# Masked attentions: scaled query copies, and mask and row maximum in one VectorE pass per query block

**Profile.** One profiled execution on the slowest core, in us unless ns is written; L12 is line 12 of the kernel. 1 busy time (PEld: TensorE's weight loads), 2 busy tenths in 40 slices (PEclk: granted clock), 3 DMA queues, 4 the chain that ended last, 5 costly groups with the idle time before them and its releaser, 6 DMA issues.

```text
span 2309.6 us, 34030 instructions
## 1 busy us (share of the span) xinstructions
PE 2127.5 (92%) x13749; PEld 1926.2 (83%) x13749; DVE 1571.5 (68%) x2603; ACT 1181.4 (51%) x2031; POOL 92.2 (4%) x160
## 2 busy tenths in 40 slices
PE   7888999898899989899988898998988999989998
PEld 7767899797799978789977688997977998868997
DVE  4675777787576777577777747677465766765776
ACT  4444455483365554445544435554544555554554
POOL 3000000000000010000000000001000000000000
PEclk9999999998999999999989899999989999999999
DMA  9413666455366553356653246664604665424662
GB/s 283 135 55 112 180 191 182 140 164 165 97 203 192 176 153 118 112 180 192 181 162 110 88 130 194 191 190 126 201 28 146 196 188 182 150 74 130 197 184 93
DMA packets 436204, 356.23 MB, mean 154 GB/s; under 512 B 15858, under 2 KB 381686, under 8 KB 436048
## 3 DMA queue, kind: packets, MB, share of 16 engines
q1 hardware_dynamic: 429296, 332.49, 47.7%
q0 software_dynamic: 6752, 21.57, 2.7%
HBM read 352.97 MB, written 1.05 MB: 153 GB/s over the span
## 4 chain that ended last, share of the span: by engine, by line
PE 80%; DVE 12%; ACT 4%; issue 2%; POOL 1%; DMA 1%; SPq 0%; DVEq 0%; ACTq 0%
PE psum L491 20%; PE psum L493 20%; PE psum L492 20%; PE psum L903 14%; PE psum L809 2%; PE psum L796 2%; DVE stat L1674 1%; DVE w_lo L1408 1%; DVE xt_lo L1423 1%; DVE x_tok L1762 1%; PE psum L766 1%; DVE e L1669 1%; ACT w_hi L1021 1%; DVE n_tok L1740 1%; DVE small L1743 1%
## 5 line engine op out<-in xcount | busy, mean ns | idle before, releaser
L1408 DVE TENSOR_TENSOR w_lo<-w_raw,w_hi 128x1024 fp32r<-128x1024 f32 x639 | 751.4, 1224 | 205.6 <-ACT w_hi L1021 203.7
L491 PE MATMUL psum<-xt_hi,w_hi 128*128 128x256 f32 x2744 | 792.4, 289 | 24.8 <-DVE w_lo L1408 15.5
L492 PE MATMUL psum<-xt_lo,w_hi 128*128 128x256 f32 x2744 | 789.2, 288 | 0.0
L493 PE MATMUL psum<-xt_hi,w_lo 128*128 128x256 f32 x2744 | 788.8, 287 | 0.0
L1021 ACT CAST w_hi<-w_raw 128x1024 fp32r<-128x1024 f32 x639 | 645.9, 1049 | 107.0 <-PE psum L493 76.6
L491 PEld LDWEIGHTS psum<-xt_hi,w_hi 128*128 128x128 f32 x2744 | 540.7, 197 | 34.7 <-DVE xt_lo L1423 11.2
L492 PEld LDWEIGHTS psum<-xt_lo,w_hi 128*128 128x128 f32 x2744 | 540.7, 197 | 4.4
L493 PEld LDWEIGHTS psum<-xt_hi,w_lo 128*128 128x128 f32 x2744 | 539.5, 197 | 0.0
L1831 DVE SCALAR_TENSOR_TENSOR qt<-psum,par,qt 128x255 f32<-128x255 f32 (+1 forms) x528 | 218.1, 476 | 165.0 <-ACT qt L1327 164.9
L491 PE MATMUL psum<-w_hi,xt_hi 128*128 128x512 f32 (+4 forms) x700 | 255.6, 365 | 10.5 <-DVE xt_lo L1423 9.8
L493 PE MATMUL psum<-w_hi,xt_lo 128*128 128x512 f32 (+4 forms) x700 | 252.6, 361 | 0.0
(11 more groups left out here) (213 smaller groups left out, 1967.7 us busy)
## 6 DMA issues: line engine op xcount, KB each, us to landing
w_raw<-in_f_w_up_dram SPq DMA_DIRECT2D x176, 512.0 KB, 5.1
w_raw<-in_f_w_down_dram SPq DMA_DIRECT2D x88, 512.0 KB, 5.1
w_raw<-in_w_up_dram SPq DMA_DIRECT2D x88, 512.0 KB, 5.2
w_raw<-in_w_down_dram SPq DMA_DIRECT2D x44, 512.0 KB, 5.0
w_raw<-in_x_w_q_dram SPq DMA_DIRECT2D x32, 512.0 KB, 4.7
w_raw<-in_x_w_o_dram SPq DMA_DIRECT2D x32, 512.0 KB, 4.8
w_raw<-in_a_w_qkv_dram SPq DMA_DIRECT2D x24, 512.0 KB, 4.7
w_raw<-in_w_in_fox_dram SPq DMA_DIRECT2D x20, 512.0 KB, 4.7
```

The source lines that it names most:

```text
L491: self.eng.matmul(out, stat[0], mov[0], start=first, stop=False)
L492: self.eng.matmul(out, stat[0], mov[1], start=False, stop=False)
L493: return self.eng.matmul(out, stat[1], mov[0], start=False, stop=last)
L1408: self.up(self.eng.tensor_tensor(self.m.lo[:, s, :], self.m.raw[:, s, :], self.m.hi[:, s, :].bitcast(F32), ALU.subtract), "w_lo", u)
```

**Old kernel.**

| what | value |
|---|---|
| median of 3 runs | 2310.67 us (2309.27 to 2310.91) |
| the profiled execution's own time | 2310.89 us |
| its span | 2309.6 us |
| TensorE matmuls busy | 2127.5 us (92%) |
| VectorE busy | 1571.5 us (68%), 2603 instructions |
| ScalarE busy | 1181.4 us (51%) |
| 106 to 150 us (most of the first sliding attention): TensorE, VectorE, ScalarE busy | 28.45, 33.87, 24.07 us of 44 |

**Reference program.**

```python
sc = einsum(q, k) * scale          # [256 queries, 256 keys]
sc = where(valid, sc, -1e30)
m = max(sc, axis=-1)               # in the sliding attention also over the head's sink
e = exp(sc - m)
o = einsum(e / sum(e), v)
```

**Change tried.** Queries of the sliding, latent and dilated attentions are multiplied by the attention's scale when ScalarE copies them out of PSUM (an ACTIVATE with a scale in place of a COPY). In these attentions the pass of 384 columns and the two reductions of a head become two `tensor_tensor_reduce`, one for each query block (128 and 256 columns): each adds the mask to the scores, writes the sum to SBUF, and gives the row maximum. The wait between mask and maximum goes; a head's score bank is released after its second pass. The cut parts are the same edit at the other query copies.

```diff
-    def turn_tokens(self, what, dst, tiles, ks):
+    def turn_tokens(self, what, dst, tiles, ks, scale=None):
...
-            self.keep(self.copies(dst, self.m.pair(ks[j // 2])[:, 0:nt, :], j, nt), what + "_t", j)
+            self.keep(self.copies(dst, self.m.pair(ks[j // 2])[:, 0:nt, :], j, nt), what + "_t", j, scale=scale)
...
-            self.keep([(m.qt[:, 2 * g:2 * g + 2, :], m.pair(4 + g % 2))], "q", g)
+            self.keep([(m.qt[:, 2 * g:2 * g + 2, :], m.pair(4 + g % 2))], "q", g, scale=LATENT.scale)
...
@@ -1665,19 +1668,26 @@
                             ins = self.eng.scalar_tensor_tensor(
                                 e[:, keys[b]], src[:, keys[b]], csum[:, b * MIX_HEADS + h:b * MIX_HEADS + h + 1],
                                 m.mask[:, keys[b]], ALU.add, ALU.add)
+                        self.up(ins, "masked", self.tag, h)
+                        self.wait_ge("masked", self.tag, h)
+                        for b in range(TB):
+                            ins = self.eng.tensor_reduce(mx[:, TB * i + b:TB * i + b + 1], e[:, keys[b]], AX, ALU.max)
                     else:
-                        ins = self.eng.scalar_tensor_tensor(e[:, 0:width], src[:, 0:width], a.scale,
-                                                            m.mask[:, 0:width], ALU.mult, ALU.add)
-                    self.up(ins, "masked", self.tag, h)
-                    self.wait_ge("masked", self.tag, h)
-                    for b in range(TB):
-                        ins = self.eng.tensor_reduce(mx[:, TB * i + b:TB * i + b + 1], e[:, keys[b]], AX, ALU.max)
+
+                        for b in range(TB):
+                            ins = self.eng.tensor_tensor_reduce(
+                                e[:, keys[b]], src[:, keys[b]], m.mask[:, keys[b]], 1.0, LEAST, ALU.add, ALU.max,
+                                mx[:, TB * i + b:TB * i + b + 1])
+                        self.up(ins, "masked", self.tag, h)
                 else:
                     ins = self.eng.tensor_reduce(mx[:, TB * i:TB * i + TB],
                                                  src.rearrange("p (b n) -> p b n", b=TB), AX, ALU.max)
-            self.after(self.step(ins))
+            if a.mask and not a.decay:
+                self.wait_ge("masked", self.tag, a.heads_of(g)[-1])
+            else:
+                self.after(self.step(ins))
             if a.sink:
-                h0 = g * n
+                h0 = g * a.per * TB
                 self.after(self.step(self.eng.tensor_tensor(mx, mx, sink[:, h0:h0 + n], ALU.max)))
             ins = self.eng.tensor_scalar(nm, mx, -(1.0 if a.mask else a.scale), None, ALU.mult)
             if a.sink:
```

More of the change, by code:

```diff
@@ L32 @@
 UNIT = 1024
+LEAST = -3.0e38
 RING = 6
@@ L1102, in sliding_attention @@
         self.units_of(BANK)
-        self.turn_tokens("q0", m.qt[:, 0:4, :], 4, (2, 3))
+        self.turn_tokens("q0", m.qt[:, 0:4, :], 4, (2, 3), SLIDING.scale)
         self.project_tokens("v", 1, kw, lambda b: m.v[:, b, 0:kw])
-        self.turn_tokens("q1", m.qt[:, 4:8, :], 4, (0, 1))
+        self.turn_tokens("q1", m.qt[:, 4:8, :], 4, (0, 1), SLIDING.scale)
         self.attention(SLIDING)
@@ L1221, in latent_attention @@
             self.wait_ge("made", self.tag, "q", g)
-            self.keep([(m.qt[:, 2 * g:2 * g + 2, :], m.pair(4 + g % 2))], "q", g)
+            self.keep([(m.qt[:, 2 * g:2 * g + 2, :], m.pair(4 + g % 2))], "q", g, scale=LATENT.scale)
             if g == 2:
-                self.turn_tokens("qr", m.qrt, C_HEADS // 2, (0, 1))
+                self.turn_tokens("qr", m.qrt, C_HEADS // 2, (0, 1), LATENT.scale)
         self.attention(LATENT)
@@ L1394, in dilated_attention @@
             if j > 0:
-                self.turn_tokens(names[j - 1], dsts[j - 1], 4 if j % 2 else 2, (0, 1) if j % 2 else (2, 3))
+                self.turn_tokens(names[j - 1], dsts[j - 1], 4 if j % 2 else 2, (0, 1) if j % 2 else (2, 3),
+                                 DILATED.scale if j <= 2 else None)
         self.values_2()
```

**Forecast.** VectorE was taken to set the pace where the change acts, in a serial loop with the transposes behind it. Saving 0.33 us on each of 52 heads gives 17 us, so 2294 us was predicted, range 2287 to 2305 us.

**Outcome.** The kernel after takes 2283.67 us (median of 4 runs, 2282.52 to 2284.74), the kernel before 2310.79 us in the same set (4 runs).

A forecast was written before the change was run, and what follows sets the result against it.

The forecast's parts named there:

- this loop: First sliding attention: one serial loop of VectorE work and transposes sets the pace; mask and maximum put about 1.11 us a head on it.
- the time of a pair of passes: Masked heads on VectorE: a pair takes 0.74 to 1.0 us, saving 0.1 to 0.37 us a head, likeliest 0.33.
- The wrong row as a model: Fused passes priced by the forgetting heads' masked adds: 346 ns at 128 columns, 476 ns at 256, 0.82 us a head.
- Overlap between passes: VectorE's fused passes: a pair takes 0.74 us if starts overlap as they do on VectorE now.
- The price of handing over the maximum: Fused passes: a pair takes 1.0 us if delivering the maximum costs something, as ScalarE's 187 ns sum reads do, about half overlapped.
- The fixed cost of an unusual instruction: Fused passes, rival: 0.25 us over the masked adds, twice a head, loses about 6 us, near 2317 us; slower had chance 0.07.
- The count of heads: Fifty-two heads (32 sliding, 8 latent, 12 dilated) have mask and maximum on the chain: 52 x 0.33 = 17 us.
- The clock, counted as nothing: Whole kernel: nothing was counted for the clock.
- The query copies: On ScalarE: they stay there with their sizes and only gain a scale; counted as nothing.
- A score bank: Masked heads: a bank coming free one reduction later harms nothing, as the next group has its own banks; counted as nothing.
- ScalarE's exponentials: Changed attentions: ScalarE finishes them before VectorE asks for them, so the saving stays on the chain.
- All the time taken was to lie on the chain: Changed attentions: the whole saving counts, as exponentials finish early and TensorE's transposes wait for VectorE; 17 us.

**Why the prediction was right in its direction and too small in its size.**

**The cause.** The sliding and dilated attentions ran at the pace of one loop: VectorE's mask and maxima of two heads, small steps, normalisation, TensorE's transposes. The fused passes cut VectorE's block in it from 2.35 to 1.24 us, and the loop from 5.21 to 4.10 us. Twenty-two such groups make 24.4 us of the 27.1 us measured. The forecast had this loop, and that all the time taken from it comes back; in the steady loop both held. With the queries scaled when they are copied but the old passes kept, the kernel took 2309.3 us against 2309.68, so the fused passes bring the gain.

**The step that failed: the time of a pair of passes.** It was put at 0.74 to 1.0 us, likeliest 0.78, so that a head would save 0.33 us; the time from one pair to the next is 0.56 us (116.84 to 117.40), where a head of before took 1.12 us counted the same way (120.88 to 122.00), so that a head saves 0.55 to 0.56 us. The wait at a group's end adds 0.11 to 0.12 us in both kernels. That mis-sized term is 22 groups x 2 x 0.22 = 9.7 us of the 10 us that the forecast fell short; the next two points take away 1.1 us and add 1.4. The first two parts below make 0.11 us of the 0.22 each; the third raised only the upper bound.

- *The wrong row as a model.* The pair was priced by the masked adds of the forgetting attention (346 and 476 ns at 128 and 256 columns), which also take a value for each partition. The fused passes have none and last 289 and 420 ns. The trace of before held better rows. VectorE's subtraction of 256 columns with one input in PSUM (whole span, by form):

```profile
L1423 DVE TENSOR_TENSOR xt_lo<-psum,xt_hi 128x256 fp32r<-128x256 f32 x33 | 13.9, 421 | 25.3 <-ACT xt_hi L1238 25.3
```

  lasts 421 ns, and the 384-column pass that was being replaced lasts 553 ns, on one line with 289 and 420 ns (about 1.02 ns a column). Two passes are 0.11 us shorter than was taken.
- *Overlap between passes.* Of the 0.82 us of two passes the forecast took off 0.04 us for it, and 0.08 at the low bound; two passes of 0.71 us overlap by 0.15, as the next pair starts before the second pass has ended. With a wait put behind each fused pass a group's block was 1.60 us and not 1.24, and the kernel took 2289.52 us: 0.12 us for each of three waits more. With no fusing, the two mask passes put ahead of the four reductions saved 0.26 us a group.
- *The price of handing over the maximum.* The high bound of 1.0 us a pair went by ScalarE's reads of its sums (187 ns, half overlapped: in the kernel before a read starts at 119.35 us and the next exponential at 119.44 us). VectorE's read lasts 83 ns and starts together with the next pass, and has 0.01 to 0.02 us of the chain each time. The fixed cost of an unusual instruction, 0.25 us over the masked adds, which was to turn the saving into a loss, is shown by no run: the fused passes last 289 and 420 ns, 57 and 56 ns less than those adds.

Two sums of the forecast do not come out of its own terms. At the bound of 0.37 us a head, 52 heads give 19.2 us and 2291.4 us, yet the range began at 2287 us with nothing named for the 4.4 us between; the measured time is below even that. And a fixed cost of 0.25 us twice a head is 26 us against the 17 saved, a loss of 9 us and not of 6.

**The count of heads was too high.** The forecast had all 52 heads on the chain. In the latent attention TensorE needs 1.31 us for a head's scores, more than VectorE's 1.18 us of mask and maxima before the change, and sets the pace; with the fused passes there alone, that attention was 1.5 us shorter and the kernel took 2308.74 us against 2309.81, no measurable gain. So 44 heads count in full. The latent attention had been counted with 8 x 0.33 = 2.6 us and gave 1.5 us.

**The clock, counted as nothing, gave a little.** In the sliding and dilated attentions the granted clock was 0.89, 0.85 and 0.89 before and 1.00, 0.95 and 1.00 after. Before, it was 0.50 for a part of each (117.5 to 119.0 us, 1254.3 to 1257.3 and 2045.5 to 2047.0 among them); after, only the second sliding attention has such a part (0.50 from 1266.5 to 1268.0 us). What the lower clock costs is seen in the transposes of two groups of the kernel before (chain of waits), the first at a granted clock of 1.00, the second at 0.50:

```profile
125.05 1.02 PE psum L796 x6
...
130.27 1.55 PE psum L796 x6
```

In a second trace of the kernel after, the second sliding attention took 35.6 us at a clock of 1.00, where the first trace has 36.2 us at 0.95. These three attentions are 25.8 us shorter, 1.4 us more than 22 x 1.11. This remainder is a balance: the clock adds to it, and the exponentials at the ends of the attentions (below) take from it. The clock was not tested by itself.

**What held.** The query copies cost and brought nothing that can be measured (2309.3 against 2309.68 us). A score bank comes free 0.64 us after its head's first pass has started, against 0.56 us before, and the loop still shortened by all 1.11 us. ScalarE's exponentials are ready when VectorE asks in the steady loop: the chain of waits of the kernel after has no step of ScalarE from 113.1 to 133 us.

**What did not hold at the ends.** All the time taken was to lie on the chain. But at an attention's ends, where no other group covers them, the exponentials are on the path now. In the first sliding attention those of the first group are (1.76 us from 109.24), and from the first group's first pass to the third's took 7.71 us before and 5.88 us after, 1.83 us less and not 2 x 1.11.

**Where the gain comes from, in parts.** With the old passes in another order (both mask passes, then the four reductions) a group's block took 2.09 us and the kernel 2303.81 us, 5.9 us less than before. So of the 1.11 us a group, 0.26 us are waits that stood open between dependent passes, and the other 0.85 us come from the reductions that are gone, most of it columns that VectorE no longer reads a second time (768 columns at 1.02 ns, an estimate of 0.79 us).

**What to carry to other kernels.**

When one engine's block sits in a serial loop, price the new instruction by a row with the same operands, the very one it replaces first, and count from start to start, not from start to end. Then ask of each stage whether the loop is what sets its pace: of the four attentions changed here, three gave the full 1.11 us a group and one about a third of it. Where fusing is not open, putting independent passes between two that depend on each other already brings a part, here a fifth.

**What the runs showed of the hardware that was not expected.**

- A fused add with a running maximum costs on VectorE about what a plain pass of two inputs costs: 289 ns at 128 and 420 ns at 256 columns, one input in PSUM, where a subtraction of 256 columns takes 421 ns. The maximum's read (83 ns) lies beside the next pass.
- A `scalar_tensor_tensor` with a constant lasts as long as a `tensor_tensor` (552 and 553 ns at 384 columns); the one that takes a value for each partition lasts 56 to 57 ns more than the fused passes at both sizes.
- A wait between two fused passes that do not depend on each other cost VectorE 0.12 us here: without it each starts 0.07 to 0.08 us before the one ahead ends, and with it VectorE is idle for 0.04 us between them.
- Unchanged code of some 320 us took 317.1, 321.3 and 318.8 us in three traces, with a granted clock of 0.98, 0.96 and 0.97.
